# A hybrid decoder layer on one core: the recurrent branch's projections as three fp32r products of high and low parts, with two intermediate results through DRAM

## The chip, the core and the metric

The kernel runs on one core of a Trainium2 chip. The metric is the device time of one execution in microseconds. The engines are TensorE (PE in the rows; PEld is its weight load), VectorE (DVE), ScalarE (ACT), GpSimd (POOL) and SyncE (SP), which only issues DMAs here. PSUM is the memory that TensorE writes its products to; SBUF holds the operands.

## What is computed

One layer of a decoder, for a prompt of 1024 tokens and for 32 further tokens (8 sequences of 4), in fp32. Of the reference, what matters here:

```python
h = rmsnorm(x, norm_mix)
z = h @ w_in        # r, k, v | decay, a, gate low-rank | q, k, v of attention | gates
# recurrent branch (RWKV-7): 16 heads of 64
prev = z of the token before
zs = z + (prev - z) * shift_mu
r, k, v, xw, xa, xg = split(zs)
decay = exp(-exp(-softplus(-(decay_w0 + tanh(xw) @ decay_w2)) - 0.5))
a = sigmoid(aaa_a0 + xa @ aaa_a2);  g = sigmoid(xg) @ gate_g2
kk = normalised k * k_k;  k = k * (1 + (a - 1) * k_a)
# per token: S = S diag(decay) + (S (-kk)) (kk * a)^T + v k^T ;  y = S r
rwkv_out = (group_norm(y) + bonus) * g
# dilated attention in three head groups, combined by softmax denominators
attn = ...
mixed = sigmoid(gate_A) * (rwkv_out @ w_branch_rwkv) + sigmoid(gate_B) * (attn @ w_branch_attn)
x = x + mixed @ w_out
x = x + square(relu(rmsnorm(x) @ w_ff1)) @ w_ff2
x = x + sigmoid(rmsnorm(x) @ w_ple_gate) * (p @ w_ple)
y = rmsnorm(x)
```

The width is 1024, that of the hidden layer of the MLP 4096. Outputs are y, the new keys and values, the recurrent states and the last projected rows.

## The kernel before

Activations lie with features on the 128 partitions: a tile `[128, 8, 1056]` is 8 blocks of 128 features for 1024 + 32 token columns. The stages follow one another:

1. **Attention** (to about 440 us): norm, the attention's projections, three head groups. `attention_ends` then combines the groups into `attn` (2 feature blocks), handles the 32 tokens, and makes the low-rank inputs of the recurrent branch (`low_in`). `low`, the activated form of these, is made by three ScalarE instructions at the head of the next stage (L1094).
2. **Recurrent branch** (`rwkv_pairs`, 486 to 1559 us): 8 pairs of heads, each in 4 units of 256 tokens; the last unit of a pair has 288, with the 32 further tokens. 32 units in all.
3. **Trunk** (1559 us to the end): gates and branch products by output tile of 128 features, output projection, MLP, embedding, last norm.

**The recurrent stage.** Its order is written out by hand: each engine runs, unit after unit, a list of steps. While unit u has its delta rule solved (an inverse by six levels of doubling, then a chain over 4 chunks of 64 tokens), unit v = u + 2 is prepared (token shift, decay, keys), unit u - 1 gets its norm and gate, and the r, k, v projections of unit u + 3 are computed. That projection is `next_unit`, a generator on TensorE that the list of unit u advances by single steps, where TensorE would wait for another engine: for k, r, v in this order it takes 8 steps over the input features, 24 steps a unit. Two constants place them, so many at each level of the inverse and at three places of each chunk of the chain:

```python
FILL_INVERSE = (4, 2, 2, 2, 1, 3)
FILL_CHAIN = ((0, 0, 2), (0, 0, 2), (2, 0, 2), (0, 2, 0))
...
for k in range(KT):
    for a in range(2):
        mm = nc.tensor.matmul(ahead[half[a], 0:width(v)], w3[:, k, n * P + a * C:n * P + a * C + C], hT[:, k, cols(v)], start=k == 0, stop=k == KT - 1)
```

Each step is two plain fp32 products (L1635), one on each half of the array's columns, side by side. The result in PSUM is taken to SBUF by `evacuate` (L1099 to 1102, ScalarE) into `raw_r`, `raw_k`, `raw_v`, one buffer each for all 1056 columns; the next of the three projections waits for that evacuation. `part` (L1108, ScalarE) and `lerp` (L1367, VectorE) form the token shift from a raw buffer and the same buffer one column earlier. For the last unit of a pair `shifted` (L1017 to 1027, GpSimd) first puts the columns before the further tokens into the raw buffers, and `lerp` waits for it.

Other steps that the text names: the masked copies of the inverse out of PSUM on VectorE (L1351, `Gs`), the products of one level (L1735), the chain's state on VectorE (L1465, `SU`) and its product (L1888), `km` on GpSimd (L1049), `samp_KX` on GpSimd for the last unit of a pair (L1068), the norm's step on VectorE (L1402, `rinv`), and `gated` (L1409 to 1413, VectorE), which writes the unit's output into the SBUF tile `rwkv_out`. SyncE reloads the weights of the next pair (3 x 512 KB into the single tile `rkv_w`), each after the last projection that reads them, writes the states out, and at the end loads the trunk's first branch weights.

**The trunk.** A wide product here is split: each operand is a sum of a high part (rounded to fp32r) and the rest, and high x high, high x low and low x high are added up in PSUM (`split_product`, L135 to 144; a plain fp32 product is `product`, L126 to 131). Weights are split as they arrive, 1024 columns at a time: the high part by a ScalarE copy (L2242), the low part by a GpSimd subtraction (L2074). `hT` is split at the trunk's start, by ScalarE (L2291) and VectorE (L2411), while TensorE runs the first branch product, `branch_product(0, 0)` (L2122). Then, for each of 8 output tiles: gate 0, branch 0, gate 1, branch 1, with the sigmoids on ScalarE (L2300).

Of the kernel before, what the change touches and what calls it, by code (L numbers as in the profile page):

```python
# [601 lines left out]
def sample_attention(nc, top, ctx, psum, att, ident, scores, vnew, V, v_in, v2_in, attn):  # L602
# [88 lines left out]
    return vector, keeping, scalar, placing, tensor, turn_back  # L691


def attention_ends(nc, top, psum, ident, scratch, attn, prefetch, samples, lora):


    with ExitStack() as ctx:
# [6 lines left out]
        sample_vector, sample_keeping, sample_scalar, sample_placing, sample_tensor, sample_back = samples(ctx)  # L704
        with nc.Block() as block:
            @block.sync
            def _(sp):
# [6 lines left out]
                sp.wait_ge(kept[2], 16)  # L714

# [139 lines left out]
def rwkv_pairs(nc, top, hT, w_pair, shift0, s0T, vec_sb, mu1, ka1, cst, psum, low_in, low, shift_sb, out, wkv_p, wkv_s, shift_out, w_mix, mix_w, mix_in):  # L855
# [6 lines left out]
    with ExitStack() as ctx:  # L862
        sb = lambda n, *s: ctx.enter_context(nc.sbuf_tensor(n, [P, *s], F32))
        three = lambda n, width=WU: [sb(f"{n}{b}", width) for b in range(3)]
        w3, lora_w, gate_w = sb("rkv_w", KT, 3 * P), sb("lora2_w", P), sb("gate_w", P)
        raws = [sb(f"raw_{z}", 1 + T) for z in "rkv"]
# [55 lines left out]

        pe_n = turns("pe_next", ["k", "r", "v"])
# [34 lines left out]
        cols = lambda u: slice(u % QUADS * QT, u % QUADS * QT + width(u))  # L958
        wide = lambda tile, u: tile[:, 0:width(u)]
# [11 lines left out]
        with nc.Block() as block:  # L971
            @block.sync
            def _(sp):
                def rkv(j, z):
                    sp.dma_start(w3[:, :, z * P:(z + 1) * P], w_pair[j, :, 0:3 * KT * P].rearrange("p (k c) -> p k c", k=KT)[:, :, z * P:(z + 1) * P]).then_inc(w3_in[z], 16)
# [7 lines left out]
                for j in range(PAIRS):  # L983
# [10 lines left out]
                    sp.dma_start(gate_w[:, :], w_pair[j, :, 3 * KT * P + P:WPAIR]).then_inc(gw_in, 16)  # L994
                    if j < PAIRS - 1:
                        pe_p.wait(sp, "aaa", j * QUADS + QUADS - 1)
                        lora(j + 1)
                    else:
                        pe_n.wait(sp, "v", UNITS - 1)
                        for dst, src in mix_loads(mix_w, w_mix):  # L1000
                            sp.dma_start(dst, src).then_inc(mix_in, 16)
                        pool_p.wait(sp, "keep8_v", j)
                        sp.dma_start(shift_out, shift_sb[:, :, :]).then_inc(shift_stored, 16)
                    vec_q.wait(sp, f"s1{QC - 1}", j * QUADS + QUADS - 1)
# [1708 lines left out]
```

## Time and profile before

| | |
|---|---|
| median of 3 runs | 2878.93 us (2878.0 to 2881.29) |
| profiled execution | 2878.3 us, span 2876.1 us |
| TensorE | busy 2715.2 us, 94% |
| weight loads | busy 2244.9 us, 78% |
| VectorE | busy 1263.5 us, 44% |
| ScalarE | busy 995.0 us, 35% |
| GpSimd | busy 454.4 us, 16% |
| mean granted TensorE clock | 0.976 of full speed |
| DMA | 150.07 MB, mean 52 GB/s |

How to read it: the busy shares are means over three stages of different kinds, so they say little about one of them; in particular the end of a matmul is modelled, and a TensorE shown as busy is not necessarily at its peak. The stage is read in windows of time, the order of the instructions of each engine in a timeline, and what ended last in the chain of waits.

### The profile page before, as it was taken

What the parts mean: (1) busy time and instruction counts of PE and PEld (TensorE: products, weight loads), DVE (VectorE), ACT (ScalarE), POOL (GpSimd) and SP (SyncE); (2) the same over time, 40 slices, a digit from 0 to 9 for tenths busy, and PEclk for the clock granted to TensorE, in tenths of its full rate; (3) what the DMA queues carried; (4) which work ended last, traced back from release to release, by engine and by line L of the source; (5) the groups of instructions that cost most, each with busy time, mean ns of one, the idle gap of its engine ahead of it and who ended that gap; (6) DMA issues with size and microseconds to landing.
All of it is one profiled execution on the core that took longest, in us unless ns stands there. A gap on an engine that the chain in (4) does not pass through costs nothing. (4 is left out here: it accounts for less than half of the span.)

```text
span 2876.1 us, 63134 instructions
## 1 busy us (share of the span) xinstructions
PE 2715.2 (94%) x27386; PEld 2244.9 (78%) x27386; DVE 1263.5 (44%) x2829; ACT 995.0 (35%) x1993; POOL 454.4 (16%) x382
## 2 busy tenths in 40 slices
PE   6999978999999999999988999999999999999997
PEld 3777765566666666666655888899999999999986
DVE  2121123477777777777765101034322222222556
ACT  2122121555555555555554110123222112221453
POOL 0000000111111111211111101112222222222243
PEclk9999968999999999999987999999999999999999
DMA  3204053001010000101001111021111111111134
GB/s 156 90 8 142 8 195 123 24 4 38 3 37 22 19 28 12 38 2 38 9 19 44 48 32 48 32 97 52 52 45 48 46 44 44 51 44 44 48 118 137
DMA packets 69165, 150.07 MB, mean 52 GB/s; under 512 B 6048, under 2 KB 45216, under 8 KB 64704
## 3 DMA queue, kind: packets, MB, share of 16 engines
q1 hardware_dynamic: 65760, 137.14, 14.2%
q10 hardware_dynamic: 3168, 9.44, 1.1%
q8 instruction: 189, 3.10, 0.4%
q14 instruction: 48, 0.39, 0.0%
HBM read 130.02 MB, written 16.54 MB: 51 GB/s over the span
## 5 line engine op out<-in xcount | busy, mean ns | idle before, releaser
L2074 POOL TENSOR_TENSOR end_w_low<-end_w_raw,end_w_high 128x1024 fp32r<-128x1024 f32 x112 | 271.7, 2426 | 1041.9 <-ACT end_w_high L2242 1041.9
L1635 PE MATMUL psum<-hT,rkv_w 128*64 128x256 f32 (+1 forms) x3072 | 412.7, 395 | 10.0 <-DMA rkv_w<-in_w_pair 8.7
L154 PE MATMUL psum<-end_ff,end_w_high 128*128 128x352 f32 x1536 | 367.1, 322 | 0.0
L1635 PEld LDWEIGHTS psum<-hT,rkv_w 128*64 128x64 f32 x3072 | 213.0, 138 | 114.5 <-issue 21.4
L154 PEld LDWEIGHTS psum<-end_ff,end_w_high 128*128 128x128 f32 x1536 | 266.2, 188 | 0.0
L154 PE MATMUL psum<-end_ff,end_w_low 128*128 128x352 f32 x768 | 246.5, 321 | 0.0
L2146 PE MATMUL psum<-end_h_high,end_w_high 128*128 128x352 f32 x744 | 240.6, 323 | 0.8 <-POOL end_w_low L2074 0.8
L2242 ACT ACTIVATE end_w_high<-end_w_raw 128x1024 fp32r<-128x1024 f32 x112 | 117.8, 1052 | 355.3 <-PE psum L154 290.1
L2146 PE MATMUL psum<-end_h_high,end_w_low 128*128 128x352 f32 x744 | 240.4, 323 | 0.0
L2452 DVE TENSOR_TENSOR rwkv_out<-rwkv_out,psum 128x352 f32<-128x352 f32 x192 | 99.7, 521 | 238.0 <-PE psum L154 238.0
L2146 PE MATMUL psum<-end_h_low_rest,end_w_high 128*128 128x352 f32 x465 | 150.8, 324 | 0.0
L154 PEld LDWEIGHTS psum<-end_ff,end_w_low 128*128 128x128 f32 x768 | 144.1, 188 | 0.0
L2421 DVE TENSOR_TENSOR end_up<-end_up,psum 128x1056 f32<-128x1056 f32 x16 | 20.1, 1254 | 275.8 <-PE psum L131 260.9
L2146 PEld LDWEIGHTS psum<-end_h_high,end_w_high 128*128 128x128 f32 x744 | 140.2, 188 | 1.2 <-POOL end_w_low L2074 1.1
L2146 PEld LDWEIGHTS psum<-end_h_high,end_w_low 128*128 128x128 f32 x744 | 140.3, 189 | 0.0
L2337 ACT ACTIVATE end_up<-end_up 128x352 f32<-128x352 f32 x96 | 47.9, 499 | 241.5 <-DVE end_up L2445 241.3
L2445 DVE SCALAR_TENSOR_TENSOR end_up<-psum,end_rinv 128x352 f32<-128x352 f32 x96 | 50.4, 525 | 168.7 <-PE psum L2146 163.2
L144 PE MATMUL psum<-end_part_high,end_w_high 128*128 128x352 f32 x552 | 123.2, 331 | 1.2 <-ACT end_up L2300 1.2
L144 PE MATMUL psum<-end_part_high,end_w_low 128*128 128x352 f32 x552 | 119.0, 323 | 0.0
L144 PE MATMUL psum<-end_part_low,end_w_high 128*128 128x352 f32 x552 | 118.8, 323 | 0.0
L2300 ACT ACTIVATE end_up<-psum 128x1056 f32<-128x1056 f32 x16 | 16.8, 1051 | 287.9 <-PE psum L144 287.9
L1211 ACT ACTIVATE SP<-SU,PC 64x64 f32<-64x64 f32 x256 | 87.5, 342 | 69.6 <-DVE SU L1465 66.3
(351 smaller groups left out, 5475.5 us busy)
## 6 DMA issues: line engine op xcount, KB each, us to landing
end_w_raw<-in_w_ff SPq DMA_DIRECT2D x64, 512.0 KB, 3.3
rkv_w<-in_w_pair SPq DMA_DIRECT2D x24, 512.0 KB, 4.1
end_w_raw<-in_w_ple SPq DMA_DIRECT2D x24, 512.0 KB, 3.6
rwkv_out<-in_kc ACTq DMA_DIRECT2D x4, 2048.0 KB, 18.1
end_w_raw<-in_w_mix SPq DMA_DIRECT2D x16, 512.0 KB, 3.8
w_qk<-in_w_qk SPq DMA_DIRECT2D x3, 1536.0 KB, 7.1
w_kv<-in_w_kv SPq DMA_DIRECT2D x3, 1536.0 KB, 8.7
rwkv_out<-in_xT SPq DMA_DIRECT2D x2, 2112.0 KB, 11.2
```

What stands on the lines that cost most here:

```text
L144: last = nc.tensor.matmul(acc[:, n, 0:TT], a[:, k, :], b[:, k, n * TT:(n + 1) * TT], start=k == 0 and b is x_hi and a is w_hi, stop=k == k ...
L154: last = nc.tensor.matmul(acc[:, n, 0:TT], a[:, k, :], b[:, k, at], start=k == 0 and b is x_hi and a is w_hi, stop=k == kt - 1 and a is w_lo)
L1211: act_q.done(f"sp{h}{c}", nc.scalar.activation(SP[half[h], :], SV[half[h], c, h, :], ACT.Copy, scale=PC[half[h], u % 2, c:c + 1]))
L1635: mm = nc.tensor.matmul(ahead[half[a], 0:width(v)], w3[:, k, n * P + a * C:n * P + a * C + C], hT[:, k, cols(v)], start=k == 0, stop=k == ...
L2074: nc.gpsimd.tensor_tensor(w_lo[:, s, :], raw[:, s, :], w_hi[:, s, :].bitcast(F32), ALU.subtract).then_inc(split_lo, 1)
L2146: last = nc.tensor.matmul(acc[c % 2][:, n, 0:TT], a, b[:, at[n]], start=k == 0 and i == 0, stop=k == KT - 1 and i == 2)
L2242: nc.scalar.activation(w_hi[:, s, :], raw[:, s, :], ACT.Copy).then_inc(split_hi, 1)
L2300: act_m.done(f"gate{b}", nc.scalar.activation(thirds(mix_gate[:, b, :]), acc[0][:, :, 0:TT], ACT.Sigmoid))
L2337: act_s.done(f"square{c}_{n}", nc.scalar.activation(up[:, c % 2, at[n]], up[:, c % 2, at[n]], ACT.Square))
L2421: vec_m.done(f"mul{b}", nc.vector.tensor_tensor(thirds(mix_gate[:, b, :]), thirds(mix_gate[:, b, :]), acc[1][:, :, 0:TT], ALU.mult))
L2445: vec_s.done(f"relu{c}_{n}", nc.vector.scalar_tensor_tensor(up[:, c % 2, at[n]], acc[c % 2][:, n, 0:TT], 0.0, rinv[:, at[n]], ALU.max, ALU ...
L2452: vec_s.done(f"add{m}_{n}", nc.vector.tensor_tensor(x[:, m, at[n]], x[:, m, at[n]], acc[m % 2][:, n, 0:TT], ALU.add))
```

## The change

- The r, k, v projections become three full-array fp32r products (high weights x high activations, high x low, low x high) in place of two half-array fp32 ones. The generator's 24 steps and their places stay.
- `hT` is split once, at the head of the recurrent stage, into `h_hi` (over the input's place, so far `rwkv_out`'s) and `h_lo` (over `hT` itself). The trunk uses these parts again and makes none of its own.
- The weights of each pair are split in new steps: `high_weights` on ScalarE (a copy of 1024 columns into the new tile `w_hi`) and `low_weights` on GpSimd (the subtraction, written over the raw weights). For the next pair, ScalarE does k and r in the list of a pair's first unit, v in that of the second; GpSimd follows. TensorE now waits for GpSimd's part instead of the DMA.
- To make room, the raw buffers hold two units instead of four: a column is copied or cleared on VectorE after `lerp` in every second unit (`vec_edge`), and `evacuate` waits for `lerp` of the unit before.
- `rwkv_out` and `attn` go through DRAM. `gated` writes in place into a bonus buffer (four in turn), SyncE stores it (`kept`), and the step that next writes this buffer waits for the store. `attn` is stored at the end of `attention_ends`, so that `low` can take its place. The trunk loads both back, after its first gate weights.
- The trunk begins with gate 0, then branch 0; the early load of the first branch weights is gone, and the places of `mixed`, `x` and the parts change.

```diff
 TensorE, next_unit
                         if v % QUADS == 0:
-                            pe.wait_ge(w3_in[n], 16 * (v // QUADS) + 16)
+                            pool_w.wait(pe, z, v // QUADS)
                         act_n.wait(pe, *before)
                         for k in range(KT):
-                            for a in range(2):
-                                mm = nc.tensor.matmul(ahead[half[a], 0:width(v)], w3[:, k, n * P + a * C:n * P + a * C + C], hT[:, k, cols(v)], start=k == 0, stop=k == KT - 1)
+                            if v == 0 and z == "k":
+                                pe.wait_ge(h_low, k + 1)
+                            for w, h, first, end in ((w_hi, h_hi, True, False), (w_hi, h_lo, False, False), (w_lo, h_hi, False, True)):
+                                mm = nc.tensor.matmul(ahead[:, 0:width(v)], w[:, n, k, :], h[:, k, cols(v)], start=k == 0 and first, stop=k == KT - 1 and end)
...
 SyncE
+                def kept(p):
+                    vec_o.wait(sp, "out", p)
+                    sp.dma_start(out[:, p // QUADS, cols(p)], wide(bonus[p % 4], p)).then_inc(out_stored[p % 4], 16)
...
 GpSimd
+                def low_weights(j, z):
+
+                    n = "rkv".index(z)
+                    act_w.wait(pool, z, j)
+                    pool_w.done(z, nc.gpsimd.tensor_tensor(w_lo[:, n, :, :], w3[:, n, :, :], w_hi[:, n, :, :].bitcast(F32), ALU.subtract))
...
                     if valid(v):
                         before(v)
                         key_mod(v)
-                    if u % QUADS == QUADS - 1:
-                        sample_blocks(u // QUADS)
+                    j, q = where(u)
+                    if q == 1 and j + 1 < PAIRS:
+                        low_weights(j + 1, "v")
+                    if q == QUADS - 1:
+                        sample_blocks(j)
                     if valid(v):
                         key_rate(v)
+                    if q == 0 and j + 1 < PAIRS:
+                        low_weights(j + 1, "k")
+                        low_weights(j + 1, "r")
...
 ScalarE
+                def high_weights(j, z):
+
+                    n = "rkv".index(z)
+                    act.wait_ge(w3_in[n], 16 * j + 16)
+                    act_w.done(z, nc.scalar.activation(w_hi[:, n, :, :], w3[:, n, :, :], ACT.Copy))
...
+                high_tiles(range(4))
+                high_weights(0, "k")
+                high_tiles(range(4, 5))
+                act.wait_ge(attn_stored, 16)
                 nc.scalar.activation(low[half[0], 0, :], low_in[half[0], 0, :], ACT.Tanh).then_inc(lowered, 1)
                 nc.scalar.activation(low[half[1], 0, :], low_in[half[1], 0, :], ACT.Copy).then_inc(lowered, 1)
                 nc.scalar.activation(low[:, 1, :], low_in[:, 1, :], ACT.Sigmoid).then_inc(lowered, 1)
+                act.wait_ge(lowered, 3)
+                high_tiles(range(5, KT))
+                high_weights(0, "r")
+                high_weights(0, "v")
                 act.wait_ge(zero, ZEROED)
...
                     pe_n.wait(act, z, v)
-                    act_n.done(z, nc.scalar.activation(raws["rkv".index(z)][:, 1 + cols(v).start:1 + cols(v).stop], wide(ahead, v), ACT.Copy))
+                    vec_p.wait(act, f"lerp_{z}", v - 1)
+                    act_n.done(z, nc.scalar.activation(raws["rkv".index(z)][:, held(v, 1)], wide(ahead, v), ACT.Copy))
...
                     values(u)
+                    if u % QUADS == 1 and j + 1 < PAIRS:
+                        high_weights(j + 1, "v")
                     if valid(u + 3):
                         evacuate(u + 3, "k")
...
                     chain(u, 2)
+                    if u % QUADS == 0 and j + 1 < PAIRS:
+                        high_weights(j + 1, "k")
...
                     if valid(u + 3):
                         evacuate(u + 3, "v")
+                    if u % QUADS == 0 and j + 1 < PAIRS:
+                        high_weights(j + 1, "r")
...
 VectorE
+                for k in range(KT):
+                    vec.wait_ge(h_high, k + 1)
+                    nc.vector.tensor_tensor(h_lo[:, k, :], hT[:, k, :], h_hi[:, k, :].bitcast(F32), ALU.subtract).then_inc(h_low, 1)
...
-                    vec_p.done(f"lerp_{z}", nc.vector.scalar_tensor_tensor(m, raws[n][:, cols(v)], mu, m, ALU.mult, ALU.add))
+                    vec_p.done(f"lerp_{z}", nc.vector.scalar_tensor_tensor(m, raws[n][:, held(v, 0)], mu, m, ALU.mult, ALU.add))
+                    if v % QUADS == 1:
+                        vec_e.done(z, nc.vector.tensor_copy(raws[n][:, 0:1], raws[n][:, EDGE:EDGE + 1]))
+                    elif v % QUADS == 3:
+                        vec_e.done(z, nc.vector.memset(raws[n][:, 0:1], 0.0))
...
                     vec_p.wait(vec, "lerp_v", v)
+                    if v >= 4:
+                        vec.wait_ge(out_stored[v % 4], 16 * (v // 4))
                     vec_p.done("bon", nc.vector.tensor_tensor(wide(bonus[v % 4], v), wide(side, v), wide(zv[v % 3], v), ALU.mult))
...
-                    vec_o.done("out", nc.vector.tensor_tensor(out[:, p // QUADS, cols(p)], wide(side, p), wide(bonus[p % 4], p), ALU.mult))
+                    vec_o.done("out", nc.vector.tensor_tensor(wide(bonus[p % 4], p), wide(side, p), wide(bonus[p % 4], p), ALU.mult))
...
 trunk, SyncE
-                        if t and not b:
+                        if not b:
                             pe_b.wait(sp, "branch1", t - 2)
                             for dst, src in mix_loads(mix_w[t % 2], ins["w_mix"][t]):
                                 sp.dma_start(dst, src).then_inc(mix_in[t % 2], 16)
+                            if t == 0:
+                                for stored in mixer_stored:
+                                    sp.wait_ge(stored, 16 * UNITS // 4)
+                                sp.dma_start(mixer[:, :, :], mixer_kept).then_inc(mixer_in, 16)
+                    if t == 0:
+                        sp.dma_start(attn[:, :, :], attn_kept).then_inc(attn_in, 16)
...
 trunk, TensorE
-                branch_product(0, 0)
                 for t in range(TILES):
                     gate_product(t, 0)
-                    if t:
-                        branch_product(t, 0)
+                    branch_product(t, 0)
                     gate_product(t, 1)
                     branch_product(t, 1)
...
 trunk, ScalarE
-                for k in range(KT):
-                    nc.scalar.activation(high[:, k, :], hT[:, k, :], ACT.Copy).then_inc(parts_hi, 1)
-                    if k == 3:
-                        gate_weights(0, 0)
-                gate_weights(0, 1)
+                for b in range(2):
+                    gate_weights(0, b)
```

## Rows read from the trace of the kernel before

**Rows 1.** Windows: us, length, busy PE, PEld, DVE, ACT, POOL; PEclk, DMA share, GB/s.

```profile
700.00:900.00 200.00, 190.60 (x3460) 134.06 (x3460) 145.26 (x412) 109.94 (x245) 35.97 (x50) 1.00 0.06 17
1500.00:1560.00 60.00, 43.78 (x804) 32.41 (x803) 33.45 (x103) 25.34 (x54) 2.29 (x2) 0.75 0.02 7
```

**Rows 2.** Timeline of TensorE, one unit: start us, us, engine, line, operation, count.

```profile
826.25 1.95 PE L1635 MATMUL psum<-hT,rkv_w 128*64 128x256 f32 x16
...
830.90 0.46 PE L1735 MATMUL psum<-Gs,XT 64*64 64x64 f32 x16
...
841.14 1.52 PE L1635 MATMUL psum<-hT,rkv_w 128*64 128x256 f32 x12
842.58 0.68 PE L1735 MATMUL psum<-XT,Gs 64*64 64x64 f32 x16
...
845.04 1.08 PE L1635 MATMUL psum<-hT,rkv_w 128*64 128x256 f32 x8
845.90 0.33 PE L1888 MATMUL psum<-SU,H 128*64 128x64 f32 x4
```

**Rows 3.** Timeline of VectorE in the same unit.

```profile
828.84 0.51 DVE L1367 SCALAR_TENSOR_TENSOR zk<-raw_k,vec_sb,zk 128x288 f32<-128x288 f32 x1
...
830.16 0.42 DVE L1351 TENSOR_TENSOR Gs<-psum,cst_sb 128x256 f32<-128x256 f32 x1
...
838.84 0.51 DVE L1367 SCALAR_TENSOR_TENSOR zv<-raw_v,vec_sb,zv 128x288 f32<-128x288 f32 x1
...
841.27 0.42 DVE L1351 TENSOR_TENSOR Gs<-psum,cst_sb 128x256 f32<-128x256 f32 x1
...
845.04 0.60 DVE L1465 SCALAR_TENSOR_TENSOR SU<-psum,PC,SP 64x64 f32<-64x64 f32 x2
```

**Rows 4.** Chain of waits at the trunk's start: start us, us, what.

```profile
1559.21 16.98 PE psum L131 x48
...
1616.13 14.20 PE psum L131 x48
1630.33 11.65 PE psum L144 x72
```

**Rows 5.** Timeline of TensorE in the attention stage.

```profile
200.92 1.89 PE L438 MATMUL psum<-qkv,pt 128*128 128x64 f32 x16
...
202.65 1.04 PE L427 MATMUL psum<-cst_sb,ex 128*128 128x128 f32 x8
```

**Rows 6.** Costliest groups: busy us, mean ns of one, idle before and its releaser.

```profile
L2074 POOL TENSOR_TENSOR end_w_low<-end_w_raw,end_w_high 128x1024 fp32r<-128x1024 f32 x112 | 271.7, 2426 | 1041.9 <-ACT end_w_high L2242 1041.9
...
L2242 ACT ACTIVATE end_w_high<-end_w_raw 128x1024 fp32r<-128x1024 f32 x112 | 117.8, 1052 | 355.3 <-PE psum L154 290.1
...
L144 PE MATMUL psum<-end_part_high,end_w_high 128*128 128x352 f32 x552 | 123.2, 331 | 1.2 <-ACT end_up L2300 1.2
```

**Rows 7.** Timeline of ScalarE, the last evacuation of one unit.

```profile
825.49 0.41 ACT L1102 ACTIVATE raw_v<-psum 128x288 f32<-128x288 f32 x1
```

**Rows 8.** Timeline of GpSimd in the unit of rows 2.

```profile
826.51 0.26 POOL L1027 COPY raw_k<-shift 128x8 f32<-128x8 f32 x1 [10.73 <-ACT zk L1108]
...
838.13 0.80 POOL L1049 TENSOR_TENSOR km<-zk,sg 128x288 f32<-128x288 f32 x1 [0.74 <-ACT sg L1146]
```

**Rows 9.** Timeline of GpSimd and VectorE in a pair's last unit.

```profile
908.27 1.90 POOL L1068 TENSOR_TENSOR samp_KX<-samp_KB,cst_sb 128x1024 f32<-128x1024 f32 x1 [6.81 <-ACT samp_KB L1219]
...
908.66 1.79 DVE L1402 SCALAR_TENSOR_TENSOR rinv<-centred,vec_sb,rinv 128x256 f32<-128x256 f32 x1
```

**Rows 10.** Timeline at the head of the recurrent stage, ScalarE and TensorE.

```profile
486.05 1.08 ACT L1094 ACTIVATE low<-rwkv_out 64x1056 f32<-64x1056 f32 x1 [2.13 <-PEq L705]
...
505.18 0.65 PE L1643 MATMUL psum<-low,lora_w 64*64 64x256 f32 x4
```

**Rows 11.** DMA issues by line: KB each, median us from issue to landing.

```profile
end_w_raw<-in_w_mix SPq DMA_DIRECT2D x16, 512.0 KB, 3.8
...
rwkv_out<-in_xT SPq DMA_DIRECT2D x1, 4224.0 KB, 14.2
```

More of the change, by code:

```diff
@@ L852, in wait, with rwkv_pairs @@
             eng.wait_ge(self.sem, turn * len(self.names) + self.names.index(name) + 1)
-def rwkv_pairs(nc, top, hT, w_pair, shift0, s0T, vec_sb, mu1, ka1, cst, psum, low_in, low, shift_sb, out, wkv_p, wkv_s, shift_out, w_mix, mix_w, mix_in):
+EDGE = 2 * QT
+def rwkv_pairs(nc, top, hT, h_hi, h_lo, w_pair, shift0, s0T, vec_sb, mu1, ka1, cst, psum, low_in, low, attn_stored, shift_sb, out, out_stored, wkv_p, wkv_s, shift_out):
     with ExitStack() as ctx:
@@ L998, in _ @@
                     else:
-                        pe_n.wait(sp, "v", UNITS - 1)
-                        for dst, src in mix_loads(mix_w, w_mix):
-                            sp.dma_start(dst, src).then_inc(mix_in, 16)
                         pool_p.wait(sp, "keep8_v", j)
                         sp.dma_start(shift_out, shift_sb[:, :, :]).then_inc(shift_stored, 16)
+                    for q in range(QUADS - 1):
+                        kept(j * QUADS + q)
                     vec_q.wait(sp, f"s1{QC - 1}", j * QUADS + QUADS - 1)
@@ L1947, in _, with trunk @@
                 gate(UNITS - 1)
-def trunk(nc, top, ins, y_out, psum, hT, places, x, attn, mix_w0, first_w, vec_sb, cst):
+def trunk(nc, top, ins, y_out, psum, parts, places, attn, attn_kept, mixer_kept, mixer_stored, vec_sb, cst):
     TILES, EIGHTH = KT, 2 * FFT
@@ L1968, in trunk @@
         sq, total = sums[:, 0:2 * T].rearrange("p (s t) -> p s t", s=2), sums[:, 2 * T:3 * T]
-        mix_gate, mix_w = up, [mix_w0, sums[:, WBR:2 * WBR]]
-        parts = high, low = sr("part_high", KT, T), sr("part_low", KT, T)
-        low_at = nc.sbuf_base - KT * T * 4
-        high_at = low_at - KT * T * 4
+        mix_gate, mix_w = up, [sums[:, s * WBR:(s + 1) * WBR] for s in range(2)]
+        mixed, x = sb("mixed", KT, T), sb("x", KT, T)
+        mixed_at = nc.sbuf_base - 2 * KT * T * 4
+        high, low = parts
+        mixer = x
         raw, w_hi, w_lo = sb("w_raw", 2, KT * P), sr("w_high", 2, KT * P), sr("w_low", 2, KT * P)
@@ L2091, in gate_product @@
                     act_m.wait(pe, f"gate{1 - b}", t + b - 1)
-                    def ready(k):
-                        if t == 0 and b == 0:
-                            pe.wait_ge(parts_lo, k + 1)
-                    pe_g.done(f"gate{b}", split_product(nc, acc[0], [tile_w(m, b) for m in (w_hi, w_lo)], parts, KT, ready))
+                    pe_g.done(f"gate{b}", split_product(nc, acc[0], [tile_w(m, b) for m in (w_hi, w_lo)], parts, KT))
                 def branch_product(t, b):
@@ L2410, in low_tiles @@
                         vec.wait_ge(done, k + 1)
-                        nc.vector.tensor_tensor(low[:, k, :], hT[:, k, :], high[:, k, :].bitcast(F32), ALU.subtract).then_inc(low_done, 1)
-                low_tiles(range(KT), parts_hi, parts_lo)
+                        nc.vector.tensor_tensor(low[:, k, :], mixed[:, k, :], high[:, k, :].bitcast(F32), ALU.subtract).then_inc(low_done, 1)
                 for t in range(TILES):
@@ L2524, in program @@
         gain = lambda n: vec_sb[:, VEC[n]:VEC[n] + KT]
-        x_in, tables_in, halves = mixer, sem("tables_in"), [sem(f"x_in{i}") for i in range(2)]
+        attn_kept = nc.dram_tensor("attention_sum", (P, 2, T), F32, kind="Internal").ap()
+        mixer_kept = nc.dram_tensor("rwkv_out", (P, KT, T), F32, kind="Internal").ap()
+        attn_stored, mixer_stored = sem("attn_stored"), [sem(f"rwkv_out_stored{i}") for i in range(4)]
+        tables_in, halves = sem("tables_in"), [sem(f"x_in{i}") for i in range(2)]
         with ExitStack() as c1:
```

66 lines of the change are left out of this document (43 added, 23 removed).

## The prediction, made before the changed kernel was run

> **What bounds the kernel now.** I read the windows first: in 200 us of the recurrent stage TensorE is busy for 190.60 us and VectorE for 145.26, at full clock, 1.00 [rows 1]. Matmul ends are modelled, so 95% does not yet say that each TensorE instruction is on the path. That is read in the timeline of one unit. A "fill" is one k step of one projection of the unit three ahead; TensorE runs 24 of them per unit, in 11 groups, at places where it would otherwise wait for another engine. Whether a shorter fill helps is decided group by group: what does the instruction behind the group wait for?
> - Four fills begin at 826.25 and take 1.95 us with the tail; three run from 841.14 to 842.58, 0.48 each; two from 845.04 to 845.90, 0.43 each [rows 2].
> - Behind the fills of level 1 stands the product of 830.90. Its operand Gs leaves VectorE at 830.16 + 0.42 = 830.58, written straight behind other work [rows 2, 3]. Only about 0.3 us is to be had up to there.
> - Behind those of level 5 stands 842.58, its operand ready at 841.69: all of that group is TensorE's. Behind the pair of the first chunk stands 845.90, its state ready at 845.64: 0.26 us to be had [rows 2, 3].
>
> So the stage alternates between TensorE and VectorE, and what hits either at the wrong place is paid.
>
> **The change, part by part.** The sum is made against the profiled execution, 2878.3 us with a span of 2876.1; the median of the runs is 2878.93, 0.6 us above it.
>
> *Fills.* A fill was two half-array fp32 products side by side; it becomes three full-array fp32r products of 256 columns (288 in every fourth unit). No fp32r product that narrow is in the trace. With 352 columns the same exchange is there: 24 fp32 products in 14.20 us, 24 times three fp32r ones in 11.65, a factor of 0.82 and 0.162 us for each of the three [rows 4]. 0.82 of 0.43 to 0.48 is 0.35 to 0.39; I take 0.36, as an estimate. Ends: sixteen full-width weight loads with 64 columns behind each ran from 200.92 to 202.65, 0.108 each [rows 5], so three cannot go much below 0.32; and 0.49, if 256 columns take the 0.162 of 352. At 0.36 the group of three gives back 0.36, a pair 0.15.
>
> The Trainium skill, TensorE: Matmul & The Clock Gate, section Back-to-back issue gap, gives N/2.4 + 2.5 ns, 109 ns for 256 columns. By it the sum would be some 10 us lower; its 149 ns for 352 columns lies below the 162 measured here, so the measurement decides.
>
> On the path of the unit at 825 us: level 1 0.26, levels 2 to 4 about 0.1 together (VectorE is there within 0.2 us of TensorE, as at level 1), level 5 0.34, and four pairs in the chunk chain at 0.15: 1.3 us. By the same test the other three units of a pair of heads give 1.3 to 1.5; mean 1.38. Units 0 to 28 carry fills: 29 x 1.38 = **-40 us**. In front of unit 0 two units' projections run between short products: **-3**.
>
> *Weight split, seven times (pairs 1 to 7).* ScalarE gets three copies of 1024 columns, 1.05 us each, GpSimd three subtractions, 2.43 us each [rows 6]. Off the path by busy time; by place not.
> - k: copied after chunk 2 of unit 0 of a pair, subtracted while VectorE reads PSUM operands. ScalarE waits for TensorE and VectorE there anyway; without that cover the copy's 1.05 would be paid. Cost 0.
> - r: copied at the end of unit 0, behind the evacuation of 825.49 + 0.41 [rows 7]; so to 826.95, subtracted to 829.4. Behind it in GpSimd's queue stands the shift fix-up of the pair's last unit, which wrote raw_k at 826.51 [rows 8]; it now ends near 830.0, two short copies later. VectorE's lerp of k, at 828.84 [rows 3], waits for it: 1.2 us late, and with it Gs of level 1, where VectorE already sets the pace. Cost 1.2.
> - v: copied in unit 1 before the evacuation of k, which TensorE's next fills wait for; subtracted right behind km, which ends at 838.13 + 0.80 = 838.93 [rows 8]. VectorE's lerp of v, two SBUF inputs, starts at 838.84 [rows 3], 0.1 us earlier; the later evacuation and the new one-column copies push it behind. What an overlap costs is in the trace: samp_KX runs on GpSimd from 908.27 to 910.17, and the VectorE operation with two SBUF inputs that starts at 908.66 takes 1.79 us [rows 9], against some 0.5 for such operations [rows 3]. So lerp v waits to about 841.4, and Gs of level 4 behind it. Cost 2.3: 2.5, less the 0.2 by which VectorE leads there.
>
> The Trainium skill, SBUF — State Buffer, section Who interferes with whom, says that a VectorE instruction with two SBUF inputs and a GpSimd instruction that reads SBUF exclude each other for the whole instruction. The trace agrees (1.79 us); by durations alone, without the rule, the v term would be near 0.5 and the sum 13 us lower.
>
> 7 x 3.5 = **+24.5**. Ends: 7 x 0.5, if the subtractions fall beside PSUM work, and 7 x 7.3, if each holds VectorE for its length.
>
> *One-column copies or clears*, 48 on VectorE: between 0 and 0.3 us each (half of the 0.60 that two 64-column operations take [rows 3]); one column is nearest the low end, 0.06: **+3**, ends 0 and 14.
>
> *Head of the stage.* Before, ScalarE's three low-rank activations began at 486.05 and TensorE, started by the weights' arrival, had three projections done at 505.18 [rows 10]. Now ScalarE does eight tile copies and a weight copy among them (9 x 1.05, then two more weight copies), VectorE eight subtractions, GpSimd three of 2.43. ScalarE reaches the last tile near 500, GpSimd ends r near 504 and v near 506, and r and v follow at 2.9 us each, the first probably at the low clock after a sparse start. Three projections done near 512: **+7**, ends +2 and +12.
>
> *Start of the trunk.* Before, TensorE began at once with a branch product that hid the splits: 16.98 us against 14.20 later, so 2.78 went on the low clock (1.2 GHz; the 60 us ahead, whose units carry no fills, have TensorE busy for 43.78 and a mean grant of 0.75 [rows 1]); then 11.65 of gate [rows 4], then 1.2 of waiting for ScalarE [rows 6]: 29.8. Now the first gate product waits for the last store's issue (no row has it by itself: 0 to 1.2, I take 0.6), its weights (3.8 [rows 11]), copy and subtraction (1.05 + 2.43), then runs 11.65 + 2.78, then the branch, 14.20: 36.5. The recurrent output comes back meanwhile: 4224 KB took 14.2 us before [rows 11], from about 1562 to 1579, before the gate ends near 1581. **+6.7**, ends +4 and +15 if that load is late.
>
> *At nothing:* the output is written in place and stored (29 of the 32 stores are behind a running unit; the next write to a buffer is four units on). SP's queue: a pair's last store stands behind the weight reloads and is issued within the unit, a whole unit before its buffer's bonus write. The attention sum's 1 MB store ends before the activations that overwrite it. Sum: -40 - 3 + 24.5 + 3 + 7 + 6.7 = -1.8, so 2876.5, say **2877**: no change worth the name.
>
> **Rivals.**
> 1. *The splits are hidden* (faster). If lerp v stays ahead of the subtraction (0.1 us decides it) and the fix-up is not late, 3.5 replaces 24.5: **2856**. For: GpSimd is busy for 35.97 of 200 us [rows 1], and a faster TensorE shifts both sides. Against: the r term is queue order, not chance.
> 2. *GpSimd's subtractions hold VectorE throughout* (slower). All 21 at 2.43 us, 51 for 24.5: **2903**. Place: between the end of one unit and level 4 of the next; it decides against the change when lerps and subtractions start in step. For: 1.79 us [rows 9]. Against: most VectorE inputs there are in PSUM.
> 3. *The change's products are no faster* (it does not do what it says). If 256 columns take the 0.162 of 352, a fill is 0.49 against 0.43 to 0.48, the 43 are lost and some 0.3 per unit added, 9 us: **2930**. Against: 0.108 per load [rows 5].
>
> **How the numbers follow.** Forecast 0.42 (2865 to 2890), rival 1 0.25, rival 2 0.18, rival 3 0.08, rest 0.07. 0.2% is 5.8 us, about what a measurement of this kernel can tell from none. Faster: 0.17 of the forecast, rival 1, 0.01. Same: 0.17 and 0.03. Slower: 0.08, rivals 2 and 3, 0.03. The range takes in rival 1 with a fill 0.03 cheaper (some 12 of the 24 are on the path, 10 us: 2846) and rival 2 with the longer head (2908); it leaves out rival 3.
>
> **What would show it.** Right: a group of three fills in about 1.1 us; units without a split some 1.4 us shorter; in unit 1 of a pair a lerp of k near 1.2 us late and a lerp of v near 2 us long or late; TensorE idle for about 7 us at the trunk's start. Wrong: fills at 0.43 or more; unit 1 no longer than unit 0; branch product 0 waiting for its input; the first unit starting at the old time.

## The result and the profile after

The changed kernel takes 2921.13 us, median of 4 runs (2917.33 to 2922.28), against 2879.61 us (2878.0 to 2881.29): slower by 1.42%, ratio 1.0142 with a 95% interval of 1.0124 to 1.0159. The profiled execution took 2921.65 us, its span is 2919.9 us, 43.8 us more than before. The forecast was 2877 us, with a range up to 2908.

The 43.8 us split by the start of each unit, which I read in VectorE's timeline as the first masked copy of a unit (L1337 before, L1400 after):

```
                          before      after    difference
start of unit 0           538.37     543.68        +5.3
units 0 to 30 together    986.72    1018.40       +31.7
start of unit 31 to end  1351.01    1357.82        +6.8
```

And the length of a unit by its place in the pair of heads (median of units 4 to 27; lowest and highest, joined by a dash, where units of one place differ). The runs of the experiments stand in the same table, since most verdicts rest on it:

```
                                 first  second       third        fourth
before                           31.00  30.11        32.80        33.44
changed kernel                   31.15  33.75-34.94  32.89        33.74
fp32 half-array steps            31.00  33.57        32.80        33.50
no split after the first pair    31.16  30.28        32.88        33.73
splits moved, first try          31.15  32.16-33.65  32.89        33.74
fp32 whole-array steps           33.05  34.73        34.59        35.26
splits moved, second try         31.15  30.26        32.88        33.75
two products a step              29.09  32.21-35.87  31.36-34.28  32.26-33.78
copies without subtractions      31.15  30.90        32.87        33.75
whole-array sums, moved splits   30.88  30.05        32.57        33.56
whole-array sums, kernel before  31.59  30.54        33.30        33.94
```

Two things stand out. Second units, in which the next pair's weights are split, are 3.6 to 4.8 us longer. And the other units, which have the shorter steps too and no split that shows in their length, are not 1.4 us shorter but 0.1 to 0.3 longer.

**The steps.** The window of the first stretch of [rows 1]:

```profile
700.00:900.00 200.00, 186.46 (x3123) 145.51 (x3117) 142.07 (x399) 111.41 (x242) 48.29 (x59) 0.99 0.08 24
```

In it TensorE is busy for 186 us instead of 191, although each step is a fifth shorter, and its weight loads take 11 us more. "Form" below is the part of the array that a product's weights fill, rows by columns, as the rows have it: `128*128` is the whole array, `128*64` half of its columns, `64*64` a quarter. TensorE's timeline, a group of four steps and a group of two in a third unit (answers to [rows 2]):

```profile
874.79 0.39 PE L1708 MATMUL psum<-h_high,rkv_w_high 128*128 128x256 f32 x1
875.02 0.28 PE L1708 MATMUL psum<-h_low,rkv_w_high 128*128 128x256 f32 x1
875.13 0.28 PE L1708 MATMUL psum<-h_high,rkv_w_low 128*128 128x256 f32 x1
...
876.20 0.28 PE L1708 MATMUL psum<-h_high,rkv_w_low 128*128 128x256 f32 x1
876.41 0.46 PE L1808 MATMUL psum<-X,LT 64*64 64x64 f32 x16
876.80 0.65 PE L1716 MATMUL psum<-yb,centre 128*64 128x256 f32 x4
877.38 0.38 PE L1708 MATMUL psum<-h_high,rkv_w_high 128*128 128x256 f32 x1
877.60 0.28 PE L1708 MATMUL psum<-h_low,rkv_w_high 128*128 128x256 f32 x1
...
878.07 0.28 PE L1708 MATMUL psum<-h_high,rkv_w_low 128*128 128x256 f32 x1
878.28 0.39 PE L1787 MATMUL psum<-cst_sb,BK 128*64 128x64 f32 x6
```

Inside a group the products follow each other at 0.118 us, a step is 0.354 us, as the forecast had it. But the first product of a group takes 0.22 to 0.23, and the product behind the last one starts 0.21 after it. Weight loads show why. The kernel before, around the same group of two, TensorE and then its loads:

```profile
858.58 0.65 PE L1643 MATMUL psum<-yb,centre 128*64 128x256 f32 x4
859.06 1.03 PE L1635 MATMUL psum<-hT,rkv_w 128*64 128x256 f32 x8
859.93 1.10 PE L1714 MATMUL psum<-cst_sb,BK 128*64 128x64 f32 x32
```

```profile
858.58 0.20 PEld L1643 LDWEIGHTS psum<-yb,centre 128*64 128x64 f32 x4
858.85 0.79 PEld L1635 LDWEIGHTS psum<-hT,rkv_w 128*64 128x64 f32 x8
```

and the loads of the changed kernel:

```profile
876.80 0.20 PEld L1716 LDWEIGHTS psum<-yb,centre 128*64 128x64 f32 x4
877.38 0.19 PEld L1708 LDWEIGHTS psum<-h_high,rkv_w_high 128*128 128x128 f32 x1 [0.39 <-issue]
877.49 0.19 PEld L1708 LDWEIGHTS psum<-h_low,rkv_w_high 128*128 128x128 f32 x1
...
878.28 0.84 PEld L1787 LDWEIGHTS psum<-cst_sb,BK 128*64 128x64 f32 x26
```

Before, the group's first weights were loaded from 858.85, 0.21 us ahead of their product, while the centring ran: both have the form `128*64`. Now load and product begin together at 877.38, and again at 878.28, where the form changes back: the next weights are no longer loaded ahead. From the first product of a group to the product behind it, in one third unit of each kernel:

```
steps in the group      4      3      2      1
before               1.88   1.44   0.87   0.49
after                1.62   1.26   0.90   0.56
0.354 n + 0.2        1.62   1.26   0.91   0.55
```

Eight of the eleven groups have two steps, one has one. For two steps the table has this one group; in the same unit the other pairs take 0.86 to 1.09 before and 0.90 to 1.09 after.

The way into a group is longer too wherever the product ahead has the form `128*64`, which the steps had before and no longer have. At the two sums it grows by 0.10 (0.48 before, 859.06 less 858.58; 0.58 after, 877.38 less 876.80), in the chunk chain by 0.10 to 0.15; where the product ahead has the form `64*64`, it stays as it was (0.31 and 0.15 behind the last product). Before, a pair of the chain starts at 845.04 [rows 2], 0.12 behind the start of the products ahead of it; after, 0.27:

```profile
844.92 0.33 PE L1921 MATMUL psum<-RB,SU 128*64 128x64 f32 x4
```

```profile
994.64 0.34 PE L1994 MATMUL psum<-RB,SU 128*64 128x64 f32 x4
994.91 0.39 PE L1708 MATMUL psum<-h_high,rkv_w_high 128*128 128x256 f32 x1
```

Added up over the eleven groups of a third unit, from the first product of a group to the one behind it takes 11.30 us before and 10.87 after, and the ways in, from the start of the last product ahead to the first of the group, 1.87 and 2.28: what the shorter steps give back, 0.4 us, the ways in take. In first units it is 0.7 and 0.8, in fourth units 0.4 and 0.8.

**The splits.** VectorE, GpSimd and ScalarE in a second unit (972.23 to 1005.98), answers to [rows 3, 8, 7]:

```profile
974.90 1.21 DVE L1410 TENSOR_TENSOR XT<-XT,cst_sb 128x256 f32<-128x256 f32 x1
976.71 0.52 DVE L1432 SCALAR_TENSOR_TENSOR zk<-raws,vec_sb,zk 128x288 f32<-128x288 f32 x1 [0.60 <-POOL raws L1053]
...
978.06 0.42 DVE L1414 TENSOR_TENSOR Gs<-psum,cst_sb 128x256 f32<-128x256 f32 x1
...
987.18 2.06 DVE L1432 SCALAR_TENSOR_TENSOR zv<-raws,vec_sb,zv 128x288 f32<-128x288 f32 x1
989.17 0.41 DVE L1414 TENSOR_TENSOR Gs<-psum,cst_sb 128x256 f32<-128x256 f32 x1
```

```profile
973.46 2.37 POOL L1041 TENSOR_TENSOR rkv_w_low<-rkv_w,rkv_w_high 128x1024 fp32r<-128x1024 f32 x1 [2.71 <-ACT rkv_w_high L1132]
...
976.41 0.20 POOL L1053 COPY raws<-shift 128x8 f32<-128x8 f32 x1
...
985.82 0.80 POOL L1075 TENSOR_TENSOR km<-zk,sg 128x288 f32<-128x288 f32 x1 [0.74 <-ACT sg L1200]
986.57 2.35 POOL L1041 TENSOR_TENSOR rkv_w_low<-rkv_w,rkv_w_high 128x1024 fp32r<-128x1024 f32 x1
```

```profile
983.18 1.04 ACT L1132 ACTIVATE rkv_w_high<-rkv_w 128x1024 fp32r<-128x1024 f32 x1
984.12 0.36 ACT L1156 ACTIVATE raws<-psum 128x256 f32<-128x256 f32 x1
```

r's subtraction ends at 975.83; until then VectorE's XT with two SBUF inputs is held (1.21 us, 0.43 in the kernel before), then its lerp of k waits 0.60 for the fix-up of 976.41, as forecast. v's subtraction starts 0.6 ahead of the lerp of v, which then takes 2.06 us instead of 0.51. ScalarE's copy of v puts the evacuation off, and with it the next steps. TensorE's waits from 520 to 1500 us (total, times, longest), the changed kernel and then the kernel before:

```profile
PE psum L1808 <- DVE Gs L1414: 19.9, 15, 1.5
```

```profile
PE psum L1735 <- DVE Gs L1351: 3.9, 4, 2.3
```

Behind such a wait the granted clock can fall. In one second unit TensorE waits 1.53 us up to 856.92 and the clock is 0.72 from 856 to 862; in the next it waits as long, up to 989.64, and the clock stays at 1.00:

```profile
856.92 0.53 PE L1808 MATMUL psum<-Gs,XT 64*64 64x64 f32 x16 [1.53 <-DVE Gs L1414]
...
989.64 0.46 PE L1808 MATMUL psum<-Gs,XT 64*64 64x64 f32 x16 [1.53 <-DVE Gs L1414]
```

Three of the seven second units that have a split are 1.2 to 1.4 us longer than the other four.

```profile
856.00:862.00 6.00, 5.08 (x81) 4.63 (x81) 2.64 (x9) 2.54 (x5) 0.21 (x1) 0.72 0.01 3
988.00:994.00 6.00, 4.38 (x89) 3.56 (x87) 3.82 (x9) 3.09 (x6) 0.93 (x1) 1.00 0.01 3
```

**Head and trunk.** TensorE at the end of the first three projections (answers to [rows 10]), then the chain of waits at the trunk's start (answers to [rows 4, 11]):

```profile
511.97 0.65 PE L1716 MATMUL psum<-attn,lora_w 64*64 64x256 f32 x4
```

```profile
1596.81 3.74 DMA end_w_raw<-in_w_mix
...
1600.57 1.06 ACT end_w_high L2317
...
1601.70 2.35 POOL end_w_low L2153
...
1604.09 13.70 PE psum L144 x72
1617.80 14.20 PE psum L131 x48
```

The three projections end at 511.97 instead of 505.18. In the trunk load, copy and subtraction now stand ahead of the first gate product, 7.28 us (1604.09 less 1596.81).

### The profile page after: what moved, and what is told of

It reads as the page before. It is cut to its first block and busy times, and to the rows that moved or that the text cites. A ratio compares the mean times of both kernels' runs of the same rounds, so it can differ in the third digit from the quotient of the medians.

```text
span 2919.9 us, 61870 instructions
## 1 busy us (share of the span) xinstructions
PE 2729.9 (93%) x26618; PEld 2334.2 (80%) x26618; DVE 1277.8 (44%) x2877; ACT 1018.2 (35%) x2017; POOL 510.4 (17%) x406
## 5 line engine op out<-in xcount | busy, mean ns | idle before, releaser
L1708 PE MATMUL psum<-h_high,rkv_w_high 128*128 128x256 f32 (+1 forms) x768 | 256.9, 335 | 19.4 <-POOL rkv_w_low L1041 13.6
L1708 PE MATMUL psum<-h_low,rkv_w_high 128*128 128x256 f32 (+1 forms) x768 | 222.2, 289 | 0.0
L1708 PE MATMUL psum<-h_high,rkv_w_low 128*128 128x256 f32 (+1 forms) x768 | 221.7, 289 | 0.0
L1708 PEld LDWEIGHTS psum<-h_high,rkv_w_high 128*128 128x128 f32 x768 | 147.4, 192 | 84.2 <-issue 47.7
L2523 DVE TENSOR_TENSOR end_x<-end_x,psum 128x352 f32<-128x352 f32 x192 | 99.6, 520 | 237.7 <-PE psum L154 237.7
L1708 PEld LDWEIGHTS psum<-h_low,rkv_w_high 128*128 128x128 f32 x768 | 148.6, 193 | 0.0
L1708 PEld LDWEIGHTS psum<-h_high,rkv_w_low 128*128 128x128 f32 x768 | 148.3, 193 | 0.0
L144 PE MATMUL psum<-h_high,end_w_high 128*128 128x352 f32 x552 | 124.4, 334 | 10.2 <-POOL end_w_low L2153 10.2
```

The costliest lines, as they stand in the source:

```text
L144: last = nc.tensor.matmul(acc[:, n, 0:TT], a[:, k, :], b[:, k, n * TT:(n + 1) * TT], start=k == 0 and b is x_hi and a is w_hi, stop=k == k ...
L1708: mm = nc.tensor.matmul(ahead[:, 0:width(v)], w[:, n, k, :], h[:, k, cols(v)], start=k == 0 and first, stop=k == KT - 1 and end)
L2523: vec_s.done(f"add{m}_{n}", nc.vector.tensor_tensor(x[:, m, at[n]], x[:, m, at[n]], acc[m % 2][:, n, 0:TT], ALU.add))
```

## The experiments

**Undo the steps alone.**

```diff
-for w, h, first, end in ((w_hi, h_hi, True, False), (w_hi, h_lo, False, False), (w_lo, h_hi, False, True)):
-    mm = nc.tensor.matmul(ahead[:, 0:width(v)], w[:, n, k, :], h[:, k, cols(v)], ...)
+for a in range(2):
+    mm = nc.tensor.matmul(ahead[half[a], 0:width(v)], w_hi[:, n, k, a * C:a * C + C].bitcast(F32), h_hi[:, k, cols(v)].bitcast(F32), ...)
```

> The changed kernel with its steps put back to two half-array plain fp32 products; they read the high parts alone, so the low parts are left out of r, k and v. All splits, stores and copies stay. Theory A (the shorter fp32r step gives back nothing, because each group of steps pays about 0.2 us at its entry and exit and VectorE absorbs the rest): units without a split keep the length they have in the changed kernel, 31.15, 32.9 and 33.75 us, within 0.3 us, and the time is 2910 to 2928 us. Rival B (the shorter step does save the 1.4 us per unit of the forecast, and the copies, stores and waits that came with it take the same amount back): every unit becomes about 1.4 us longer, 29 units, so about 2960 us.

2917.65 us, ratio to before 1.0139 (1.0122 to 1.0156). First and third units are back at 31.00 and 32.80 us, those of the kernel before, the fourth at 33.50. So in the units the new steps cost 0.1 to 0.25 us each, they save nothing; and in-place output, stores, waits on the raw buffers and one-column copies cost at most 0.06 a unit. Rival B falls. In front of unit 0 the shorter steps do pay: here unit 0 starts at 549.19, in the runs with fp32r steps at 543.3 to 546.4.

**Take the splits away.**

```diff
-act_w.done(z, nc.scalar.activation(w_hi[:, n, :, :], w3[:, n, :, :], ACT.Copy))
+s, e = (slice(0, KT), P) if j == 0 else (slice(0, 1), 1)
+act_w.done(z, nc.scalar.activation(w_hi[:, n, s, 0:e], w3[:, n, s, 0:e], ACT.Copy))
```

(the same for the subtraction; the third product of these pairs reads the high weights)

> The changed kernel without the weight split of pairs 1 to 7: the copy and the subtraction work on one column, the products go on with the first pair's parts (so r, k, v of pairs 1 to 7 are computed from the first pair's weights). Theory A (the splits cost 3.5 us in the second unit of a pair, plus about 1.2 us where TensorE's clock falls after the wait): that unit is 30.1 to 30.5 us long instead of 33.75 to 35.1, and the time is about 2892 us, 2888 to 2897. Rival B (the splits are mostly hidden and that unit is long for another reason, such as the waits on the smaller raw buffers): above 2910 us.

2894.32 us, 1.0059 (1.0042 to 1.0076); second units 30.28. The splits cost 33.75 less 30.28, 3.47 us a pair, and the falls of the clock in second units are gone with them.

**Move the splits, first try.**

```diff
 GpSimd, in a second unit: r (so far at the end of the first) behind the shift fix-up and keys, v behind the lerp
+if q == 1 and j + 1 < PAIRS:
+    low_weights(j + 1, "r")
...
 if q == 1 and j + 1 < PAIRS:
+    vec_p.wait(pool, "lerp_v", v)
     low_weights(j + 1, "v")
...
 ScalarE: high_weights(j + 1, "v") behind evacuate(u + 3, "k")
```

> The changed kernel with two subtractions of GpSimd and one copy of ScalarE moved: r is subtracted behind the shift fix-up and the key products, v behind VectorE's lerp of v (a wait), and ScalarE copies v behind the evacuation of k. The same work, only other places. Theory A (the cost is one of place: r holds the fix-up, v holds the lerp, the copy holds the evacuation): second units of a pair fall to 30.2 to 30.9 us, TensorE's clock stays at full speed there, and the time is about 2896 us, 2890 to 2902. Rival B (wherever GpSimd's 2.4 us subtraction stands, it holds up VectorE for about its length): second units stay at 33 us or more and the time is 2912 us or more.

2913.91 us, 1.0129 (1.0112 to 1.0146): a miss. The time lies where rival B had it, second units are 32.16 to 33.65. VectorE and GpSimd in one second unit:

```profile
848.25 2.21 DVE L1505 COPY PC<-pr 128x4 f32<-128x4 f32 x1
...
855.47 0.51 DVE L1434 SCALAR_TENSOR_TENSOR zv<-raws,vec_sb,zv 128x288 f32<-128x288 f32 x1
```

```profile
847.90 2.54 POOL L1041 TENSOR_TENSOR rkv_w_low<-rkv_w,rkv_w_high 128x1024 fp32r<-128x1024 f32 x1
...
856.06 2.37 POOL L1041 TENSOR_TENSOR rkv_w_low<-rkv_w,rkv_w_high 128x1024 fp32r<-128x1024 f32 x1 [0.55 <-DVE zv L1434]
```

v is settled: its lerp takes 0.51 again. r's subtraction now holds another instruction, a copy of four columns within SBUF, which takes 0.17 elsewhere. The Trainium skill, SBUF — State Buffer, section Who interferes with whom, counts VectorE's copies among the operations that can take the pair of ports shared with GpSimd; this row agrees.

**Move them, second try.**

```diff
 ScalarE, first unit of a pair
+high_weights(j + 1, "k")
 chain(u, 2)
-high_weights(j + 1, "k")
+high_weights(j + 1, "r")
...
 GpSimd, second unit
+vec_p.wait(pool, "lerp_v", v)
 low_weights(j + 1, "v")
```

(ScalarE's copy of v stands behind the evacuation of k, as in the first try.)

> The changed kernel with the same splits at third places: ScalarE copies k ahead of the third chunk and r behind it, so that GpSimd subtracts both within the first unit of a pair, while VectorE reads from PSUM; v is copied behind the evacuation of k and subtracted behind VectorE's lerp of v, as in the last try. There r's subtraction had held a VectorE copy of four columns (2.21 us instead of 0.17). Theory A (cost of place alone): second units of a pair take 30.3 to 30.7 us, the time is that of the run without splits, 2894 us, within 2890 to 2901. Rival B (some VectorE instruction from SBUF is held wherever the 2.4 us stand, one of them per subtraction): second or first units stay about 1.5 to 2 us longer, 2905 us or more.

2894.0 us, 1.0058 (1.0044 to 1.0072), second units 30.26, with all the work done: the time of the run without splits, so the cost was one of place and rival B falls. GpSimd's three subtractions:

```profile
823.80 2.37 POOL L1041 TENSOR_TENSOR rkv_w_low<-rkv_w,rkv_w_high 128x1024 fp32r<-128x1024 f32 x1 [3.73 <-ACT rkv_w_high L1133]
826.99 2.37 POOL L1041 TENSOR_TENSOR rkv_w_low<-rkv_w,rkv_w_high 128x1024 fp32r<-128x1024 f32 x1 [0.82 <-ACT rkv_w_high L1133]
...
844.47 2.37 POOL L1041 TENSOR_TENSOR rkv_w_low<-rkv_w,rkv_w_high 128x1024 fp32r<-128x1024 f32 x1 [0.53 <-DVE zv L1433]
```

The first two lie beside copies and masks of VectorE that read PSUM, the third behind the lerp.

**Copies alone.** The subtractions of pairs 1 to 7 on one column, ScalarE's copies whole.

> The changed kernel with ScalarE's copies of the weights whole and GpSimd's subtractions of pairs 1 to 7 on one column (the third product reads the high weights there, so low weights are left out of r, k, v of those pairs). Theory A (of the 3.5 us in a pair's second unit about 0.6 is ScalarE's copy of v ahead of the evacuation, the rest GpSimd's hold on VectorE): second units take 30.8 to 31.0 us, the time is about 2898 us, 2894 to 2903. Rival B (the copies do the harm, by delaying the parts and the fix-up): second units stay above 32.5 us, 2910 us or more.

2897.65 us, 1.0069 (1.0054 to 1.0084), second units 30.90. Of the 3.47 us 0.62 are ScalarE's copy of v, the rest comes with GpSimd's subtractions.

**Two products a step.**

```diff
-((w_hi, h_hi, True, False), (w_hi, h_lo, False, False), (w_lo, h_hi, False, True))
+((w_hi, h_hi, True, False), (w_hi, h_lo, False, True))
```

> The changed kernel with two fp32r products per step instead of three: low weights x high activations is left out of r, k and v. Splits and all else stay. A step is 0.118 us shorter, 24 of them 2.8 us per unit. Theory A (TensorE sets the pace at most places; what ate the forecast's gain is the entry and exit of each group): units without a split become 1.5 to 2.5 us shorter, the time about 2865 us, 2850 to 2880. Rival B (VectorE sets the pace, so that a shorter step gives nothing): they become less than 0.7 us shorter, 2900 us or more.

2896.77 us, 1.0082 (1.0057 to 1.0106). Where the clock holds, units are 1.5 to 2.1 us shorter for 2.8 us of products less, as theory A has it: TensorE sets the pace at most places. The theory of the run with half-array steps also had VectorE absorb part of the gain; that is not needed for the explanation, since the longer ways into the groups account for it. The forecast missed by 30 us all the same, since units of one place come out at several lengths. Two third units, by windows:

```profile
733.69:765.05 31.36, 28.50 (x492) 21.29 (x488) 23.97 (x77) 16.99 (x39) 5.17 (x7) 1.00 0.02 6
...
863.71:896.47 32.76, 29.91 (x492) 22.49 (x488) 23.96 (x77) 17.41 (x40) 5.17 (x7) 0.95 0.02 7
```

The same 492 products, and the units are 1.4 us apart; the granted clock is 1.00 in the one and 0.95 in the other. Over 100 us from 1260 it is 0.90, where the changed kernel has 1.00. Second units come out at 32.2 or at 35.8 us for another reason first of all: in the long ones v's subtraction holds the lerp of v, as in the changed kernel, in the short ones the lerp starts 0.1 to 0.2 us earlier in the unit and is free. VectorE in one of each (unit starts 697.82 and 957.81):

```profile
714.35 2.52 DVE L1432 SCALAR_TENSOR_TENSOR zv<-raws,vec_sb,zv 128x288 f32<-128x288 f32 x1
...
974.10 0.51 DVE L1432 SCALAR_TENSOR_TENSOR zv<-raws,vec_sb,zv 128x288 f32<-128x288 f32 x1
```

The granted clock is 0.86 over the long ones and 0.89 over the short ones.

**Whole array or fp32r?** One plain fp32 product on the whole array per step.

```diff
+mm = nc.tensor.matmul(ahead[:, 0:width(v)], w_hi[:, n, k, :].bitcast(F32), h_hi[:, k, cols(v)].bitcast(F32), start=k == 0, stop=k == KT - 1)
```

> The changed kernel with each step as one plain fp32 product on the whole array instead of three fp32r ones, reading the high parts alone (the low parts are left out of r, k, v). Theory A (the 0.2 us that a group of steps pays at its entry and exit belong to the whole-array weights, which the trace shows being loaded only when the half-array products ahead are through): a group of two takes about 1.07 us to the next product, against 0.87 in the kernel before, units become about 1.5 us longer than with half-array fp32 steps, and the time is 2950 to 2975 us. Rival B (it belongs to fp32r): a group of two takes 0.87 us, and the time is that of the run with half-array fp32 steps within 6 us.

2966.94 us, 1.0309 (1.0292 to 1.0326). The group of two:

```profile
898.67 0.65 PE L1715 MATMUL psum<-yb,centre 128*64 128x256 f32 x4
899.25 1.13 PE L1707 MATMUL psum<-h_high,rkv_w_high 128*128 128x256 f32 x4
900.31 1.15 PE L1786 MATMUL psum<-cst_sb,BK 128*64 128x64 f32 x32
```

1.06 us to the product behind (0.87 on the half array), the way in 0.58 (899.25 less 898.67): the same extra, with no fp32r in it. Rival B falls. The forecast's gain is real and is cancelled: in first units half-array fp32 is 31.00, the whole array makes it 33.05 (+2.05), fp32r takes it to 31.15 (-1.90); 24 steps by 0.43 less 0.354 are 1.8.

**Fewer changes of form, and more.** Three sums beside groups of steps on the whole array, in both kernels.

```diff
+def whole(out, weights, moving):
+    return nc.tensor.matmul(out, weights[:, 0:P], moving, start=True, stop=True)
-pe_p.done("ksum", in_halves(wide(side, v), ones2, wide(norm, v)))
+pe_p.done("ksum", whole(wide(side, v), ones2, wide(norm, v)))
```

(the same for centring and variance)

> The changed kernel with the splits at the places of the last run (2894 us), and three sums that stand beside groups of steps (key sum, centring, variance) as one plain fp32 product on the whole array instead of two on its halves. Nothing is left out. Theory A (TensorE pays about 0.1 us whenever the form of the weights in the array changes, 64x64, 128x64 or 128x128, since the next weights are then not loaded ahead): three changes of form fewer in each unit, 0.2 to 0.3 us per unit, 32 units, so 2884 to 2889 us. Rival B (the cost belongs to the fp32r groups themselves, or the whole-array sum costs as much more): units stay within 0.1 us, 2891 to 2897 us.

> The kernel before, its steps on half the array as they were, with the same three sums on the whole array. Theory A (cost of a change of form): here the same edit adds three changes of form in each unit, so units become 0.2 to 0.35 us longer and the time about 2886 us, 2882 to 2890. Rival B (a whole-array sum is simply faster or slower by itself): the time moves the same way as in the run with the whole-array steps.

With the whole-array steps and moved splits 2885.81 us, 1.0027 (1.0017 to 1.0038), units 0.2 to 0.3 shorter; with the half-array steps 2889.95 us, 1.0042 (1.0028 to 1.0055), units 0.4 to 0.6 longer. One edit, opposite signs, as a cost of changes of form demands. The second is some 0.2 us a unit more than forecast; what the rest is was not tried. The 8.2 us between the first of these runs and that of the moved splits are not all of that kind: in the profiles, units 29 and 30, where the clock is low, give 3.3 of them.

None of these runs beats the kernel before. The best one reaches unit 31 at 1525.50 us, where the kernel before is at 1525.09; from there to the end it takes 1359.4 us against 1351.0, for the most part the trunk's start.

## Why the prediction was wrong, and where it was right

- **The fills: wrong.** The step that failed is "At 0.36 the group of three gives back 0.36, a pair 0.15" and with it the -40. The price of one step was right (0.354). But the sum took it as a price per step, whatever stands around it. The rows from which 0.36 came are long runs of one form, in the trunk and in the attention; here a group of two on the whole array stands between half- and quarter-array products, and each group pays some 0.2 us for weights that are not loaded ahead. In a third unit a pair gives -0.04 to +0.06 instead of 0.15, the three gives 0.18 instead of 0.36, and the longer ways in, for which the sum had no term, take what is left. Measured, the term is about +5 us (0.17 by 29 units, from the run that undoes the steps alone) instead of -40. The 45 us between explain the result: 2877 and 45 are 2922. What the other terms missed by is small and cancels: the clock +3.7, the head +1.3, the one-column copies -2.6, and unit 0 itself is 1.3 us shorter than before. The Trainium skill has the rule that speaks against this change, and the prediction did not weigh it: TensorEngine Tiling (Array Packing), section Key Properties, says that a change of tiling mode, not of the tile alone, drains TensorE. The rows and the two runs with whole-array sums agree.
- **The weight splits: right in mechanism and sum, the two shares less so.** +24.5 was forecast; 7 by 3.47 are 24.3. r acted as said: fix-up late, lerp late (976.71, 4.48 us into the unit, 3.01 before). But against the run without splits the masked copy Gs is 1.49 us late at level 1 and only 0.80 at level 2, then 3.47 from level 4 to the end of the unit. So r costs about 0.8 instead of 1.2, and v about 2.7 instead of 2.3; that the two misses cancel is luck. Of v's part, 0.62 are ScalarE's copy ahead of the evacuation, which the text named and did not price; the hold on the lerp is the rest. What came on top is the clock: 3.7 us over three units.
- **One-column copies, +3: too dear.** Each takes 0.06 (a clear) or 0.15 us (a copy), and the run that undoes the steps shows at most 0.06 us a unit.
- **Head: right.** Three projections "near 512": 511.97. Unit 0 starts 5.3 us later, where +7 and -3 made 4; the -3 lies within the 3 to 6 us by which the run with half-array steps starts later than those with fp32r ones.
- **Trunk: right.** +6.7 forecast, +6.8 measured.
- **At nothing: right**, by first and third units that are as long as before to 0.01 us once the steps are undone.
- **The rivals.** The first (splits hidden) and the second (51 us of splits) fall with the 24.3. Nearest in time was the third, 2930 us at a chance of 0.08: the products would be no faster. That is the effect, but not its mechanism: 256 columns take 0.118 us, not the 0.162 of 352, and it is the group that is no faster. The prediction asked what a product costs, and not what stands on either side of it.
- **The sign.** Slower had 0.37, faster 0.43, and the range ended at 2908, 13 us short, because the only case with no gain from the steps was tied to a price per product against which the row of 0.108 spoke.

## What to carry to other kernels

A faster form of a product is priced by the group in which it stands, its neighbours' form included: where TensorE goes back and forth between tile forms, look in the weight-load rows at whether the next weights start ahead of their product. Here a GpSimd subtraction of 2.4 us on two SBUF inputs was free beside VectorE work on PSUM and held a lerp for 1.55 us and even a copy of four columns in SBUF for 2.04; the same seven splits cost 24 us, or nothing that the times show (2894.0 us against 2894.3 without them), by their place alone. A copy of 1.04 us ahead of an evacuation on ScalarE cost 0.62.

## What was not expected of the hardware

A VectorE copy of 128x4 within SBUF took 2.21 us beside a GpSimd subtraction. And with a third of the steps' products gone the granted clock fell below 1.00 in units that had it at 1.00 with all of them: third units of 31.36 us at 1.00 stand beside others of 32.76 at 0.95. Of the gain that single units show at full clock (1.7 us on average, some 49 us over 29 units) 28.4 us are in the total of units 0 to 30; of the rest about half goes with the clock and half with the lerp of v that is held in three second units. Why the clock falls in some units and not in others of the same kind was not tried and stays open.
